# Strict causal mask of stick-breaking attention: from GpSimd selects to a matmul into the scores

## The diff under test

GpSimd's masks, and the semaphores around them, go. A 128x128 identity and a 128x128 tile that is -1.0e30 where a key is not strictly before the query, both bf16, are built once by GpSimd at the start. After the two matmuls of a block's scores, one bf16 matmul of identity and mask is accumulated onto the last 128 keys of `sc`; the sigmoids of such a score are 1 and 0. The scan now waits for the second of the two sigmoids (`sig_done`), and the product that follows the scan has no wait on a mask of its own.

```diff
--- before.py
+++ after.py
@@ -7,10 +7,12 @@
 ACT = mybir.ActivationFunctionType
 F32 = mybir.dt.float32
 F32R = mybir.dt.float32r
+BF16 = mybir.dt.bfloat16
 I32 = mybir.dt.int32
 
 P = 128
 HALF = 512
+NEG = -1.0e30
 EPS = 1e-6
 
 
@@ -175,6 +177,8 @@
         w_lo = at("w_lo", 16, [P, 2, KT, P], F32R)
 
         ident = at("ident", 24, [P, P])
+        ident_bf = at("ident_bf", 24.5, [P, P], BF16)
+        mask_neg = at("mask_neg", 24.75, [P, P], BF16)
         vec_rows = at("vec_rows", 25, [27, P])
         cols = at("cols", 25.5, [P, 27])
         scratch = at("scratch", 25.6875, [P, 1])
@@ -327,10 +331,7 @@
         stack_ready = sem("stack_ready")
         twin_done = [sem("twin_done0"), sem("twin_done1")]
         scores_ready = sem("scores_ready")
-        surv_out = sem("surv_out")
         sig_done = sem("sig_done")
-        surv_masked = sem("surv_masked")
-        beta_masked = sem("beta_masked")
         scan_done = sem("scan_done")
         w_ready = sem("w_ready")
         tr_ready = sem("tr_ready")
@@ -624,6 +625,14 @@
         def _(pool):
 
             pool.memset(surv[:, :, :], 1.0).then_inc(const_done, 1)
+            pool.memset(ident_bf[:, :], 0.0).then_inc(const_done, 1)
+            pool.memset(mask_neg[:, :], 0.0).then_inc(const_done, 1)
+            pool.wait_ge(const_done, 3)
+            pool.affine_select(out=ident_bf[:, :], in_=ident_bf[:, :], compare_op=ALU.not_equal, fill=1.0, base=0,
+                               pattern=[[-1, P]], channel_multiplier=1).then_inc(const_done, 1)
+            pool.affine_select(out=mask_neg[:, :], in_=mask_neg[:, :], compare_op=ALU.is_gt, fill=NEG,
+                               base=0, pattern=[[-1, P]], channel_multiplier=1).then_inc(const_done, 1)
+
             pool.wait_ge(x_normed, ST)
             for k in range(4):
                 top, low = wrow[k % 2][:, 0, :], wrow[k % 2][:, 1, :]
@@ -638,31 +647,15 @@
                 pool.wait_ge(wsum_done, 4 * k + 3)
                 pool.tensor_tensor(ts[:, 3, :], low[:, 0:HALF], ts[:, 1, :], ALU.subtract).then_inc(wsum_done, 1)
 
-            def mask_block(i, step):
-
-                n, keys = 16 * i + step, (step % 8 + 1) * P
-                own = surv[:, step % 2, keys - P:keys]
-                pool.wait_ge(surv_out, n + 1)
-                pool.affine_select(out=own, in_=own, compare_op=ALU.is_gt, fill=1.0, base=0, pattern=[[-1, P]],
-                                   channel_multiplier=1).then_inc(surv_masked, 1)
-                own = beta[:, step % 2, keys - P:keys]
-                pool.wait_ge(sig_done, n + 2)
-                pool.affine_select(out=own, in_=own, compare_op=ALU.is_gt, fill=0.0, base=0, pattern=[[-1, P]],
-                                   channel_multiplier=1).then_inc(beta_masked, 1)
-
-            for i in range(PAIRS):
-                for step in range(16):
-                    mask_block(i, step)
-
             pool.wait_ge(g_done, 8 * PAIRS)
             pool.memset(mask8[:, :, :], 1.0).then_inc(const_done, 1)
             pool.memset(reset[:, :], 1.0).then_inc(const_done, 1)
             pool.memset(sT[:, :, :, :], 0.0).then_inc(const_done, 1)
-            pool.wait_ge(const_done, 4)
+            pool.wait_ge(const_done, 8)
 
             pool.affine_select(out=mask8[:, :, :], in_=mask8[:, :, :], compare_op=ALU.is_ge, fill=0.0, base=CH,
                                pattern=[[0, ST], [1, CH]], channel_multiplier=-1).then_inc(const_done, 1)
-            pool.wait_ge(const_done, 5)
+            pool.wait_ge(const_done, 9)
             pool.affine_select(out=mask8[0:CH, :, :], in_=mask8[0:CH, :, :], compare_op=ALU.is_ge, fill=0.0, base=0,
                                pattern=[[0, ST], [1, CH]], channel_multiplier=-1).then_inc(const_done, 1)
             pool.memset(reset[:, 0:SEQ:CH], 0.0).then_inc(const_done, 1)
@@ -766,6 +759,9 @@
             first_tile(2, 5, 1, [])
             for k in range(KT):
                 low_rank(1, k)
+            pe.wait_ge(const_done, 5)
+
+
             pe.wait_ge(lr_out, 2)
 
             def pair(i):
@@ -782,9 +778,12 @@
                         keys = (qt + 1) * P
                         for c0 in range(0, keys, HALF):
                             c1 = min(keys, c0 + HALF)
+                            last = c1 == keys
                             lhs = q_st[e][:, P * qt:P * qt + P]
                             pe.matmul(sc[:, c0:c1], lhs, k_hi[e][:, c0:c1], start=True, stop=False)
-                            mm = pe.matmul(sc[:, c0:c1], lhs, k_lo[e][:, c0:c1], start=False, stop=True)
+                            mm = pe.matmul(sc[:, c0:c1], lhs, k_lo[e][:, c0:c1], start=False, stop=not last)
+                        mm = pe.matmul(sc[:, keys - P:keys], ident_bf[:, :], mask_neg[:, :],
+                                       start=False, stop=True)
                         mm.then_inc(scores_ready, 1)
                     for n, r in enumerate(ROUNDS):
                         if r[0] == "v" and r[1] == step:
@@ -1183,8 +1182,7 @@
                     if step < 16:
                         keys = (step % 8 + 1) * P
                         act.wait_ge(scores_ready, 16 * i + step + 1)
-                        act.activation(surv[:, step % 2, 0:keys], sc[:, 0:keys], ACT.Sigmoid, scale=-HD ** -0.5)\
-                            .then_inc(surv_out, 1)
+                        act.activation(surv[:, step % 2, 0:keys], sc[:, 0:keys], ACT.Sigmoid, scale=-HD ** -0.5)
                         act.activation(beta[:, step % 2, 0:keys], sc[:, 0:keys], ACT.Sigmoid, scale=HD ** -0.5)\
                             .then_inc(sig_done, 1)
                     for n, r in enumerate(ROUNDS):
@@ -1678,11 +1676,10 @@
                         keys = (step % 8 + 1) * P
                         s = surv[:, step % 2, 0:keys]
 
-                        dve.wait_ge(surv_masked, 16 * i + step + 1)
+                        dve.wait_ge(sig_done, 16 * i + step + 2)
                         dve.tensor_tensor_scan(s[:, ::-1], s[:, ::-1], s[:, ::-1], 1.0, ALU.mult, ALU.bypass)\
                             .then_inc(scan_done, 1)
                         dve.wait_ge(scan_done, 16 * i + step + 1)
-                        dve.wait_ge(beta_masked, 16 * i + step + 1)
                         dve.tensor_tensor(beta[:, step % 2, 0:keys], beta[:, step % 2, 0:keys],
                                           surv[:, step % 2, 1:keys + 1], ALU.mult).then_inc(w_ready, 1)
                     for n, r in enumerate(ROUNDS):
@@ -1788,7 +1785,7 @@
                     dve.wait_ge(act_step, 5 * hp + 2)
                     dve.tensor_tensor(t2, t2, t1, ALU.subtract).then_inc(dve_step, 1)
                     dve.wait_ge(dve_step, 7 * hp + 1)
-                    dve.wait_ge(const_done, 7)
+                    dve.wait_ge(const_done, 11)
 
                     dve.tensor_tensor_scan(t1, reset[:, :], t2, 0.0, ALU.mult, ALU.add).then_inc(dve_step, 1)
                 elif kind == "log2":
```

## The computation

```python
def _stick_breaking(q, k, v):
    for blk in range(seq // Q_BLOCK):            # Q_BLOCK = 128
        start = blk * Q_BLOCK
        end = start + Q_BLOCK
        ...
        z = jnp.einsum('bhqd,bhkd->bhqk', qb, kb).astype(jnp.float32) * scale
        mask = s_idx < t_idx
        log_one_minus = jnp.where(mask, jax.nn.log_sigmoid(-z), 0.0)
        suffix = lax.cumsum(log_one_minus, axis=3, reverse=True) - log_one_minus
        weights = jnp.where(mask, jnp.exp(jax.nn.log_sigmoid(z) + suffix), 0.0)
        outs.append(jnp.einsum('bhqk,bhkd->bhqd', weights.astype(vb.dtype), vb))
```

## Baseline

| | before |
|---|---|
| time, median of 3 runs | 815.6 us (814.75 to 815.95) |
| profiled execution: its time, its span | 815.6 us, 813.8 us |
| granted TensorE clock, mean | 0.994 |
| TensorE busy (matmul) | 788.6 us, 97% |
| VectorE busy | 581.1 us, 71% |
| ScalarE busy | 410.2 us, 50% |
| GpSimd busy | 111.2 us, 14% |
| the 64 scans (VectorE) | 88.1 us, 1377 ns each |
| the 64 + 64 masks (GpSimd) | 25.7 and 36.9 us, 401 and 577 ns each |

### One profiled run, no edit

One profiled execution on the slowest core, in us unless ns is written; L12 is line 12 of the kernel. 1 busy time (PEld: TensorE's weight loads), 2 busy tenths in 40 slices (PEclk: granted clock), 3 DMA queues, 4 the chain that ended last, 5 costly groups with the idle time before them and its releaser, 6 DMA issues.

```text
span 813.8 us, 11961 instructions
## 1 busy us (share of the span) xinstructions
PE 788.6 (97%) x4377; PEld 664.0 (82%) x4377; DVE 581.1 (71%) x811; ACT 410.2 (50%) x706; POOL 111.2 (14%) x168
## 2 busy tenths in 40 slices
PE   6999999999999999999999999999999999999796
PEld 5778888887888888889889888888888888888685
DVE  6529996988799698945646655665467776879865
ACT  7536675765666466663253153344433333565432
POOL 0542221211222132320000000000000000012500
PEclk9999999999999999999999999999999999999899
DMA  9862011212110220121110001244333444383222
GB/s 321 283 207 52 27 44 38 51 50 52 47 31 26 52 52 27 31 75 52 53 53 1 27 26 52 91 155 134 138 104 106 124 125 126 129 318 160 104 103 104
DMA packets 72485, 76.33 MB, mean 94 GB/s; under 512 B 3804, under 2 KB 57207, under 8 KB 71928
## 3 DMA queue, kind: packets, MB, share of 16 engines
q1 hardware_dynamic: 72386, 75.71, 28.9%
q10 hardware_dynamic: 54, 0.01, 0.0%
HBM read 55.79 MB, written 15.73 MB: 88 GB/s over the span
## 4 chain that ended last, share of the span: by engine, by line
PE 74%; DVE 11%; issue 6%; ACT 3%; POOL 2%; DMA 1%; DVEq 0%; ACTq 0%; POOLq 0%
PE pj L722 20%; PE ob L968 5%; PE sc L968 5%; PE tr L1020 4%; PE pj L860 4%; PE ob L1020 4%; DVE surv L1682 4%; PE pj L1020 4%; PE sc L1020 3%; PE pj L738 3%; PE ob L808 3%; PE pj L841 3%; PE tr L818 2%; DVE wt_lo L1728 2%; PE tr L1078 2%
## 5 line engine op out<-in xcount | busy, mean ns | idle before, releaser
L722 PE MATMUL pj<-h_lo,w_hi 128*128 128x512 f32 x336 | 133.2, 396 | 0.0
L722 PE MATMUL pj<-h_hi,w_lo 128*128 128x512 f32 x336 | 132.6, 395 | 0.0
L722 PE MATMUL pj<-h_hi,w_hi 128*128 128x512 f32 x336 | 132.0, 393 | 0.0
L1682 DVE TENSOR_TENSOR_SCAN surv<-surv 128x128 f32<-128x128 f32 (+3 forms) x64 | 88.1, 1377 | 11.5 <-POOL surv L646 11.3
L722 PEld LDWEIGHTS pj<-h_hi,w_lo 128*128 128x128 f32 x336 | 63.2, 188 | 12.5 <-issue 0.5
L722 PEld LDWEIGHTS pj<-h_hi,w_hi 128*128 128x128 f32 x336 | 63.2, 188 | 12.6 <-issue 0.2
L722 PEld LDWEIGHTS pj<-h_lo,w_hi 128*128 128x128 f32 x336 | 63.1, 188 | 12.4 <-issue 0.3
L1229 ACT ACTIVATE wt_hi<-tr 128x512 fp32r<-128x512 f32 (+2 forms) x96 | 43.7, 490 | 43.7 <-PE tr L818 42.1
L1605 DVE TENSOR_TENSOR w_lo<-w_raw,w_hi 128x1024 fp32r<-128x1024 f32 x33 | 40.3, 1222 | 26.6 <-ACT w_hi L1120 26.4
L677 POOL TENSOR_TENSOR os<-mT 128x512 f32<-128x512 f32 x3 | 5.1, 1702 | 380.6 <-DVE mT L2081 370.9
L646 POOL TENSOR_SCALAR_AFFINE_SELECT surv<-surv 128x128 f32<-128x128 f32 x64 | 25.7, 401 | 222.3 <-ACT surv L1186 222.3
(11 more groups left out here) (396 smaller groups left out, 2017.2 us busy)
## 6 DMA issues: line engine op xcount, KB each, us to landing
w_raw<-in_w_in SPq DMA_DIRECT2D x30, 512.0 KB, 3.7
y_scratch<-y_ring SPq DMA_DIRECT2D x28, 256.0 KB, 2.0
graw<-in_w_in SPq DMA_DIRECT2D x14, 512.0 KB, 5.2
y_back<-y_scratch SPq DMA_DIRECT2D x14, 512.0 KB, 5.2
x_t<-in_x SPq DMA_DIRECT2D x8, 512.0 KB, 6.2
wrow<-in_w_out SPq DMA_DIRECT2D x4, 1024.0 KB, 7.4
w_scratch<-wsum SPq DMA_DIRECT2D x4, 1024.0 KB, 5.0
wout_raw<-in_w_out SPq DMA_DIRECT2D x8, 512.0 KB, 7.5
```

Of the source, the lines that this page charges most:

```text
L722: mm = pe.matmul(pj[bank][:, :], (w_lo if p == 2 else w_hi)[:, slot, k, :], (h_lo if p == 1 else h_hi)[:, k, HALF * h:HALF * h + HALF], st ...
L1682: dve.tensor_tensor_scan(s[:, ::-1], s[:, ::-1], s[:, ::-1], 1.0, ALU.mult, ALU.bypass)\
```

## Measured

New time over old: 1.0072, so slower.

The kernel became slower: 821.0 us (820.03 to 822.64) against 815.28 us (814.75 to 815.95), four runs each (the fourth run of the kernel before took 814.95 us and moved its median), a ratio of 1.0072 (95% interval 1.0053 to 1.0091), or 5.7 us.

The account below looks back on a forecast made before the run. About half of each attention pass was taken as bound by TensorE's stream, half by VectorE's string; masks (2.4 to 4.4 us) and late scan (0 to 1.2) summed to 2.4 to 5.6 us slower, taken as 2.6: 818.2 us, range 813 to 821.5.

Parts of the forecast that it names:

- The direction: Whole kernel: slower by over 0.2%, chance 0.53; within 0.2% had 0.27, faster by over 0.2% had 0.20.
- Masks on the limiting engine: Attention loop: 64 added mask matmuls, sixteen a pass, some ten exposed on TensorE, cost 2.4 to 4.4 us in four passes.
- The late scan less what GpSimd's absence saves: Scan waits for the second sigmoid, less 0.13 us saved before each product: 0 to 0.3 us a pass, 0 to 1.2 in all.
- the rival to the sum: TensorE's slack takes in every mask and VectorE's saved waits, some 0.5 us a pass, shorten its half: 813.6 us; no own chance.
- GpSimd's masks are not on TensorE's path, and VectorE loses little by them: Removed, two masks per score block: off TensorE's path; VectorE's wide product waits 0.13 us each for GpSimd's other mask.
- TensorE's slack may swallow part of the masks: TensorE's 1.6 us of slack a pass may absorb part of the masks, so the lower end, 2.6 us, was taken.
- the sum: Exposed mask matmuls plus the later scan less saved waits, over four passes: 2.4 to 5.6 us slower.

## Review

### Why the prediction was right about the direction and the range, and too low in size

The main cause: the change puts two costs into each of the four passes of the attention loop, and gets back less than their sum. A mask now takes TensorE's time, and the scan starts late, after the second sigmoid. With the mask matmul alone (no GpSimd masks, the scan started after the first sigmoid) a pass is 73.73 us, with the late scan alone (nothing masked) 73.40, with neither 72.73, with both, which is the change, 74.59, and before it was 73.43. So the masks on TensorE cost 1.00 us, the later start of the scan 0.67, the two together 0.19 more than their sum, and GpSimd's absence gives back 0.70: 1.16 us a pass, 4.6 us in four, of 5.7 us measured (821.0 against 815.28 us). The profiled spans differ by 4.8 us, and the interval of the measured loss reaches from 4.3 to 7.4 us. Either of the two costs taken out brings the kernel to 816.3 or 816.4 us, where the kernel before took 815.8 in the same round.

GpSimd's masks had a price too. In the kernel before, the chain runs twice a pass through the second sigmoid and GpSimd's mask of its result, before VectorE lets TensorE's transposes go. In the 896-key step (start us, us, what):

```profile
229.54 0.92 ACT beta L1188
...
230.52 1.71 POOL beta L650
```

The direction had a chance of 0.53, and 821.0 us lies near the upper end of the range, 821.5. Step by step:

- **Masks on the limiting engine, ten of sixteen exposed at 0.06 to 0.11 us, 0.6 to 1.1 us a pass: right.** In the step of 768 keys the space between the last score matmul and the second projection matmul went from 0.36 to 0.47 us, 0.11 a mask, and TensorE's busy time says 0.107 (1.71 us for sixteen masks alone). 1.00 us a pass is nine such masks out of sixteen, and 1.19 with the late scan in place (74.59 less 73.40) is eleven. A second mask matmul in each step kept TensorE busy for 0.93 us more, added 0.65 us to the pass and raised the time to 824.45 us, so most of what the stream takes up counts. The figure of the Trainium skill, TensorE: Matmul & The Clock Gate, section Back-to-back issue gap, is about 81 ns for a 128-column matmul in a stream with weight loads. The trace differs from it both ways, with 110 ns for the first mask and 60 for a second in a row, and these measured prices decide.
- **The late scan less what GpSimd's absence saves, 0 to 0.3 us a pass: near as a difference, by luck, and wrong in both terms.** The later wait was said to be mostly hidden, since VectorE usually came later than either releaser. It costs 0.67 us by itself: without the mask matmul, moving the wait from the first to the second sigmoid raised the idle time before the eight scans of 512 keys from 0.8 to 4.2 us, and before the eight of 896 from 0.3 to 2.3. The saving was put at the product's wait for GpSimd's second mask, 0.13 us each at 896 keys; it is 0.70 us a pass (73.43 less 72.73). Only the rival to the sum had come near it, with 0.5 us a pass. 0.67 less 0.70 is -0.03 us, and 0.16 with the 0.19 that the two costs add together: two errors cancelled.
- **GpSimd's masks are not on TensorE's path, and VectorE loses little by them: wrong.** As the two lines above show, the mask of the second sigmoid's result is on the chain, with 1.71 us in the 896-key step, and VectorE waited 0.19 us for it there. The larger part is that VectorE's instructions take longer beside GpSimd's, which the prediction did not have: the same 84 of a pass take 63.43 us with the masks and 62.76 without, 0.67 us more. Selects on a tile that nobody uses, put into the kernel with neither cost, did it too: VectorE went from 62.76 to 63.26 us and the pass from 72.73 to 73.24. How the 0.70 us divide exactly between waiting and such delay stays open.
- **TensorE's slack may swallow part of the masks, so the lower end of 2.4 to 5.6 us: wrong.** This step made the forecast 818.2 us where 821.0 came. Slack did take in part of the masks: with the mask matmul alone, TensorE's idle time in a pass fell from 1.33 to 0.62 us, so 0.71 of the masks' 1.71 us. But these are the masks that the sum had already left out when it counted ten of sixteen; taking the slack off again counted it twice. The sum before this step reached up to 5.6 us, and 5.7 were measured.

### What to carry to other kernels

When work moves to the engine that limits, price it by the space between starts in its new neighbours, and take off the slack once. When a wait is merged with a later one, look at the shapes apart: here VectorE stood idle before the eight scans of 896 keys for 0.2 us before the change and 3.6 after, before those of 512 keys for 2.3 and 5.1, and before those of 640 keys not at all. A little-used engine is not free of cost to its neighbour either, but taking its work away pays only if the work does not come back on the critical one: the mask as a matmul is even with GpSimd's masks once the scan starts after the first sigmoid (816.32 us, ratio 1.0011).

### What the runs showed of the hardware that was not expected

A select of 128x128 on GpSimd takes 0.29 us by itself, and up to 2.05 when it starts while VectorE scans. In the kernel before, GpSimd's and VectorE's instructions in the 896-key step, from the timeline of each (start us, us, engine, line, what, idle before):

```profile
229.79 0.29 POOL L646 TENSOR_SCALAR_AFFINE_SELECT surv<-surv 128x128 f32<-128x128 f32 x1 [3.96 <-ACT surv L1186]
230.52 1.70 POOL L650 TENSOR_SCALAR_AFFINE_SELECT beta<-beta 128x128 f32<-128x128 f32 x1 [0.44 <-ACT beta L1188]
```

```profile
230.11 2.02 DVE L1682 TENSOR_TENSOR_SCAN surv<-surv 128x896 f32<-128x896 f32 x1
232.33 1.09 DVE L1686 TENSOR_TENSOR beta<-beta,surv 128x896 f32<-128x896 f32 x1 [0.19 <-POOL beta L650]
```

The select that began at 230.52 ended at 232.22, just after the scan's end at 232.13, and the product then waited 0.19 us for it. The Trainium skill, SBUF — State Buffer, section SBUF: two separate sides, has VectorE and GpSimd arbitrate for a shared pair of ports, held for the whole instruction when VectorE has two inputs in SBUF and GpSimd reads SBUF. The rows agree for GpSimd, whose select ended only after the scan. The other way round the cost was smaller: a scan of 768 keys that began 0.04 us after a select (225.57 and 225.53 us) took 1.86 us, where such scans take 1.75 without GpSimd's masks.

A bf16 matmul of 128 columns between float32r ones cost the stream 0.11 us where it stood alone and 0.06 as the second in a row, by the starts in the 768-key step; the first projection matmul behind it was spaced 0.31 us from the next, against 0.24 before. Whether the change of type is the reason is not shown.
